# A mixer whose first three units run on x times the norm weights, with the parameters loaded in two transfers

### Which function is being tuned?

```python
def rms_norm(x, w, eps=NORM_EPS):
    y = x * lax.rsqrt(jnp.mean(x * x, axis=-1, keepdims=True) + eps)
    return y * w

def hybrid_mixer(hn, ...):
    proj = hn @ w_in
    (gdn_qkv, gdn_z, gdn_b, gdn_a, s5_u, lru_x, lru_y,
     ret_q, ret_k, ret_v, ret_g, gate_logits) = split_in(proj)
...
def reference(x, ...):
    for l in range(DEPTH):
        x = x + 0.5 * swiglu(rms_norm(x, ffn1_norm[l]), ffn1_w_gate[l], ffn1_w_up[l], ffn1_w_down[l])
        x = x + hybrid_mixer(rms_norm(x, mix_norm[l]), positions, w_in[l], ...)
        x = x + 0.5 * swiglu(rms_norm(x, ffn2_norm[l]), ffn2_w_gate[l], ffn2_w_up[l], ffn2_w_down[l])
    return rms_norm(x, final_norm)
```

### Which lines change?

The high and low parts of x times the mixer's norm weights go to buffers of their own (xrh, xrl) while the last products of the first feed-forward block are still added to x, and ba, qkv0 and qkv1 run on them (`LATE_PROJ`). The sums of the norm stand between the tiles of the first halves of ba and qkv0, and the inverse is spread at the start of qkv0's second half, into two banks: one for VectorE to scale the 8 tiles for the units from qkv2 on, one that ScalarE copies to `invb`. The results of ba, qkv0 and qkv1 are multiplied by `invb` when VectorE takes them from their banks; before, ScalarE copied them. VectorE prepares the low parts of the weight pieces of lx and ly ahead of the decay and the rows made from it. The parameters come in two transfers in each layer, the matrices apart; in the first layer behind pieces 5 and 14, and the constants behind piece 24 instead of 16. The core of the diff:

```diff
@@ -145,7 +147,7 @@
 
 
 MAIN = ([(f"gu1_{m}", "dve") for m in range(MF)] + [(f"dn1_{j}", "dve") for j in ("0", "1", "2", "3a", "3b")]
-        + [("invm", "dve")] + [(n, "act") for n in PROJ] + [(f"g{i}", "act") for i in range(16)]
+        + [(n, "dve" if n in LATE_PROJ else "act") for n in PROJ] + [(f"g{i}", "act") for i in range(16)]
         + [(f"mg{m}{ab}", "dve") for m in range(KD) for ab in "ab"] + [(f"wo{i}", "dve") for i in ("0", "1", "2", "3a", "3b")]
         + [(f"gu2_{m}", "dve") for m in range(MF)] + [(f"dn2_{j}", "dve") for j in ("0", "1", "2", "3a", "3b")])
 LEVEL_UNITS = [()] + [("xy",)] * (LEVELS - 2) + [("ty",)]
...
@@ -282,6 +284,7 @@
         ropec, ropes = two("ropec", 1)[:, 0, :], two("ropes", 1)[:, 0, :]
         mx_sq = big[:, 32 * P:40 * P].rearrange("p (k t) -> p k t", k=4)
         turns_a, turns_b = flat8, ret
+        xrh, xrl = two("xrh", KD, dt=F32R, over="ret"), two("xrl", KD, dt=F32R, over="qkv")
         squared = flat8
         s5n = lxp[:, :, 3:]
         go = ly
@@ -293,10 +296,10 @@
         side = Units(SIDE, psum[3:7])
         ybank = psum[7]
         sum_banks = psum[6:8]
-        inv_bank = psum[5]
+        inv_bank, norm_bank = psum[5], psum[4]
 
         once = {n: nc.alloc_semaphore(n) for n in (
-            "small_loads", "masks", "position_load", "x_load", "x_load2", "tables_load", "pre_dve", "remainders",
+            "small_loads", "masks", "position_load", "x_load", "x_load2", "tables_load", "remainders",
             "squares_in", "squares_added", "sums_in", "rms_in", "inv_in", "pre_act", "pre_pool", "fin_dve", "fin_pe", "stored",
             "raw0", "raw1", "raw2", "high", "low_dve", "low_pool", "part", "main", "main_dve", "main_act", "side", "side_dve", "side_act", *PER_LAYER)}
         per_layer = {}
@@ -422,15 +425,18 @@
             for i in range(max(Now.layer * NP, RAW_SLOTS), (Now.layer + 1) * NP):
                 sp.wait_ge(*low_ready(i - RAW_SLOTS))
                 sp.dma_start(slot(raw, i), weight_piece(i)).then_inc(once[f"raw{i % RAW_SLOTS}"], 16)
-                if i == 10:
-                    sp.dma_start(par[:, NORMS:], layer_params(0)[:, NORMS:]).then_inc(S("par"), 16)
-                if i == 16:
+                if i == 5:
+                    sp.dma_start(par[:, NORMS:MATS], layer_params(0)[:, NORMS:MATS]).then_inc(S("par"), 16)
+                if i == 14:
+                    sp.dma_start(par[:, MATS:], layer_params(0)[:, MATS:]).then_inc(once["par_mats"], 16)
+                if i == 24:
                     sp.dma_start(cst[:, EARLY:], consts[:, EARLY:]).then_inc(once["tables_load"], 16)
                 if Now.layer + 1 < DEPTH and i == piece_at("dn2_0.0"):
                     sp.wait_ge(*since("hh", MF + MF // 2))
-                    sp.wait_ge(*since("scaled", 2 * KD))
+                    sp.wait_ge(*since("scaled", 3 * KD))
                     Now.layer += 1
-                    sp.dma_start(par[:], layer_params(Now.layer)).then_inc(S("par"), 16)
+                    sp.dma_start(par[:, 0:MATS], layer_params(Now.layer)[:, 0:MATS]).then_inc(S("par"), 16)
+                    sp.dma_start(par[:, MATS:], layer_params(Now.layer)[:, MATS:]).then_inc(once["par_mats"], 16)
                     Now.layer -= 1
 
         def tensor_layer(pe):
...
@@ -496,6 +495,8 @@
                 wh, wl = piece(f"{unit}.{o}")
                 if unit.startswith("wo"):
                     high, low = mgh, mgl
+                elif unit in LATE_PROJ:
+                    high, low = xrh, xrl
                 else:
                     high, low = xh, xl
                 for k in range(KD):
@@ -527,13 +528,17 @@
 
             def late_inverse(f):
 
-                if f == 2:
+                if f == "m":
+                    pe.wait_ge(*since("inv_rms", 1))
+                elif f == 2:
                     pe.wait_ge(*since("inv_rms", 2))
                 elif Now.layer:
                     pe.wait_ge(*since("inv_rms", 0))
                 else:
                     pe.wait_ge(once["inv_in"], 1)
                 for j in range(2):
+                    if f == "m":
+                        mm(norm_bank[:, j * P:(j + 1) * P], inv_rms[:, j:j + 1].to_broadcast([P, P]), ident, start=True, stop=True)
                     last = mm(inv_bank[:, j * P:(j + 1) * P], inv_rms[:, j:j + 1].to_broadcast([P, P]), ident, start=True, stop=True)
                 last.then_inc(once["inverse"], 1)
 
...
@@ -561,7 +566,7 @@
 
             def ffn(f, which_after):
                 units = [f"gu{f}_0", f"gu{f}_1"]
-                scaled = lambda k: since("scaled", KD * (f - 1) + k + 1)
+                scaled = lambda k: since("scaled", 2 * KD * (f - 1) + k + 1)
                 if f == 2:
                     first_two(units, scaled, 0, early={6: lambda: late_sums(1)}, mid={2: lambda: late_inverse(2)})
                 elif Now.layer:
@@ -601,16 +606,17 @@
             if not Now.layer:
                 pe.wait_ge(once["small_loads"], 16)
                 keep_busy(24)
-            ffn(1, 0)
-            keep_busy(3)
-            pe.wait_ge(*since("inv_rms", 1))
-            inverse_norms("m")
-
-            first_two(["ba", "qkv0"], norm_tile, 7)
-            for unit in PROJ[2:8]:
+            ffn(1, None)
+            first_two(["ba", "qkv0"], lambda k: since("scaled", KD + k + 1), 0,
+                      early={5: lambda: late_sums(0)}, late={0: lambda: late_inverse("m")})
+            pair("qkv1")
+            half("qkv2", 0, {k: lambda k=k: pe.wait_ge(*norm_tile(k)) for k in range(KD)})
+            half("qkv2", 1)
+            for unit in PROJ[4:8]:
                 pair(unit)
 
             pe.wait_ge(S("par"), 16)
+            pe.wait_ge(*since("par_mats", 16))
             pe.wait_ge(once["tables_load"], 16)
             pe.wait_ge(S("lru_conv"), 1)
             xc = tmpA
@@ -921,12 +927,14 @@
                     if tiles.start == 7:
                         A(scratch, eps_col, ACT.Sqrt)
                     act.wait_ge(S("main_dve"), main.taken(unit))
+                    if which == 0:
+                        high_scaled(xrh, "nm", range(tiles.start, tiles.stop))
                     if which == 1:
-                        high_scaled("n2", range(tiles.start, tiles.stop))
+                        high_scaled(xh, "n2", range(tiles.start, tiles.stop))
                     if which == 2 and Now.layer + 1 < DEPTH:
                         Now.layer += 1
                         act.wait_ge(S("par"), 16)
-                        high_scaled("n1", range(tiles.start, tiles.stop))
+                        high_scaled(xh, "n1", range(tiles.start, tiles.stop))
                         Now.layer -= 1
                     A(squared[:, tiles, :], x[:, tiles, :], ACT.Square).then_inc(S("squares"), 1)
                     if unit == "dn1_2" and not Now.layer:
@@ -934,18 +942,15 @@
                         A(ropes, tmpD[:, 0, :], ACT.Sin)
                         A(ropec, tmpD[:, 1, :], ACT.Sin).then_inc(once["pre_act"], 1)
 
-            def high_scaled(wname, ks):
+            def high_scaled(dst, wname, ks):
 
                 for k in ks:
-                    A(xh[:, k, :], x[:, k, :], ACT.Identity, scale=par_(wname, k, k + 1)).then_inc(S("xh"), 1)
-
-            def high_inputs(norm):
+                    A(dst[:, k, :], x[:, k, :], ACT.Identity, scale=par_(wname, k, k + 1)).then_inc(S("xh"), 1)
+
+            def high_inputs():
 
                 for k in range(KD):
-                    if k < KD - 1:
-                        act.wait_ge(*since("xf", k + 1))
-                    else:
-                        act.wait_ge(S("main_dve"), main.taken(f"inv{norm}"))
+                    act.wait_ge(*since("xf", k + 1))
                     A(xh[:, k, :], flat8[:, k, :], ACT.Copy).then_inc(S("xh"), 1)
                     if k % 4 == 3:
                         split_to(split[0] + 1)
...
@@ -1035,30 +1040,39 @@
             if not Now.layer:
                 stack_masks()
             squares(0)
+            split_to(split[0] + 1)
             rms(0)
-            high_inputs("m")
+            split_to(split[0] + 1)
+            copy_inverse(2)
+            high_inputs()
 
 
             split_to(piece_at("qkv1.0") + 1)
-            act.wait_ge(S("main"), main.ready("ba"))
-            A(tmpB[:, 0, :], main.bank("ba")[:, 0:SEQ], ACT.Identity, bias=par_("dtb")).then_inc(S("main_act"), 1)
-            act.wait_ge(S("main_act"), main.taken("ba"))
+            act.wait_ge(S("main_dve"), main.taken("ba"))
+            link(A(tmpB[:, 0, :], tmpB[:, 0, :], ACT.Identity, bias=par_("dtb")))
             link(A(tmpF[:, 0, :], tmpB[:, 0, :], ACT.Abs))
             split_to(piece_at("qkv1.1") + 1)
             link(A(tmpF[:, 0, :], tmpF[:, 0, :], ACT.Exp, scale=-1.0))
-            split_to(piece_at("qkv2.0") + 1)
+            split_to(piece_at("lx.0") + 1)
             A(tmpF[:, 1, :], tmpF[:, 0, :], ACT.Ln, bias=1.0).then_inc(S("ln1p"), 1)
```

(74 more changed lines are left out.)

### What does the profiler show before the change?

One profiled execution on the slowest core, in us unless ns is written; L12 is line 12 of the kernel. 1 busy time (PEld: TensorE's weight loads), 2 busy tenths in 40 slices (PEclk: granted clock), 3 DMA queues, 4 the chain that ended last, 5 costly groups with the idle time before them and its releaser, 6 DMA issues. The chain is left out here.

```text
span 1333.0 us, 27445 instructions
## 1 busy us (share of the span) xinstructions
PE 1301.6 (98%) x11728; PEld 1266.9 (95%) x11728; DVE 930.6 (70%) x1435; ACT 659.6 (49%) x953; POOL 230.0 (17%) x183
## 2 busy tenths in 40 slices
PE   8999999999999999999999999999999999999997
PEld 8899999998888999999999999999978899999997
DVE  5788675896857866666658885567788588566654
ACT  6544646753234464444455446477422455544542
POOL 1000011004834610000100000100166263000000
PEclk9999999999999999999999999999999999999999
DMA  5655564544132556556545555545422345455562
GB/s 196 239 170 198 188 195 140 173 155 132 65 127 95 168 174 197 187 188 228 190 159 190 190 184 195 176 152 166 159 96 73 120 141 185 160 186 187 181 216 91
DMA packets 61465, 220.24 MB, mean 165 GB/s; under 512 B 6944, under 2 KB 7200, under 8 KB 60960
## 3 DMA queue, kind: packets, MB, share of 16 engines
q1 hardware_dynamic: 61344, 218.50, 49.6%
HBM read 217.42 MB, written 1.05 MB: 164 GB/s over the span
## 5 line engine op out<-in xcount | busy, mean ns | idle before, releaser
L447 PE MATMUL bank<-xh,whi 128*128 128x256 f32 x2256 | 638.4, 283 | 8.6 <-DVE wlo L1303 7.5
L448 PE MATMUL bank<-xl,whi 128*128 128x256 f32 x2256 | 631.2, 280 | 0.0
L449 PE MATMUL bank<-xh,wlo 128*128 128x256 f32 x2256 | 630.9, 280 | 0.0
L1303 DVE TENSOR_TENSOR wlo<-raw,whi 128x1024 fp32r<-128x1024 f32 (+1 forms) x384 | 469.2, 1245 | 229.3 <-ACT whi L905 227.9
L905 ACT ACTIVATE whi<-raw 128x1024 fp32r<-128x1024 f32 (+1 forms) x414 | 419.8, 1035 | 176.6 <-PE bank L449 98.1
L447 PEld LDWEIGHTS bank<-xh,whi 128*128 128x128 f32 x2256 | 425.1, 188 | 15.5 <-issue 8.4
L448 PEld LDWEIGHTS bank<-xl,whi 128*128 128x128 f32 x2256 | 425.2, 188 | 0.2
L449 PEld LDWEIGHTS bank<-xh,wlo 128*128 128x128 f32 x2256 | 425.0, 188 | 0.0
L449 PE MATMUL bank<-hh,wlo 128*128 128x256 f32 x704 | 197.0, 280 | 0.0
L447 PE MATMUL bank<-hh,whi 128*128 128x256 f32 x704 | 196.7, 279 | 0.0
L448 PE MATMUL bank<-hl,whi 128*128 128x256 f32 x704 | 196.6, 279 | 0.0
(11 more groups left out here) (366 smaller groups left out, 1445.8 us busy)
## 6 DMA issues: line engine op xcount, KB each, us to landing
raw<-weights SPq DMA_DIRECT2D x350, 512.0 KB, 3.8
raw<-weights SPq DMA_DIRECT2D x64, 448.0 KB, 4.0
cst<-consts SPq DMA_DIRECT2D x1, 1088.0 KB, 8.2
par<-params SPq DMA_DIRECT2D x1, 1072.5 KB, 8.7
par<-params SPq DMA_DIRECT2D x1, 1060.5 KB, 9.5
x<-x_in SPq DMA_DIRECT2D x2, 512.0 KB, 7.7
y_out<-ret SPq DMA_DIRECT2D x4, 256.0 KB, 2.3
ropec<-positions SPq DMA_DIRECT2D x1, 128.0 KB, 8.7
```

Source lines behind the costliest of these rows:

```text
L447: mm(out, w[0], a[0], start=start, stop=False)
L448: mm(out, w[0], a[1], start=False, stop=False)
L449: return mm(out, w[1], a[0], start=False, stop=stop)
L1303: V.tensor_tensor(slot(wlo, i), slot(raw, i), r32(slot(whi, i)), ALU.subtract).then_inc(S("low_dve"), 1)
```

### How long did it take before?

| | |
|---|---|
| Device time, median of 3 runs | 1333.11 us (1332.14 to 1333.88) |
| Device time of the profiled execution | 1334.75 us |
| Span in the profile | 1333.0 us |
| TensorE (PE) busy | 1301.6 us, 98% |
| VectorE (DVE) busy | 930.6 us, 70% |
| ScalarE (ACT) busy | 659.6 us, 49% |
| GpSimd (POOL) busy | 230.0 us, 17% |
| Granted TensorE clock, mean | 0.996 of full speed |
| Read from HBM | 217.42 MB, 164 GB/s with the writes |

### What did the forecast say?

TensorE, busy 98% of the span, was taken to bound the kernel. Saving 2 x 1.5 us in the mixers plus 2.5 us at the parameters, 5.5 us, gave 1333.1 - 5.5 = 1327.6 us, range 1321.5 to 1332.5.

### Did it help?

New time over old: 0.9981, so close to no change.

The changed kernel takes 1330.43 us, median of 20 runs, against 1333.01 us before, also 20 runs: 2.6 us less, ratio 0.9981 with a 95% interval of 0.9973 to 0.9989. The prediction was 1327.6 us, 5.5 us less. The measured time lies in the range that was given with it; a change within 0.2%, which 0.9981 is, had been given a chance of 0.18. One execution of the changed kernel took 1402.83 us at a granted clock of 0.85 and one of the kernel before 3975.65 us; the ratio leaves both out. The profiled execution of the changed kernel took 1330.66 us with a span of 1328.9 us.

The account below looks back on a forecast made before the run.

Parts of the forecast that it names:

- 2.5 us from the parameters: First layer's parameter load: an early, small transfer removes VectorE's 2.57 us wait ahead of TensorE's 3.25 us wait; 2.5 us, once.
- The hole: TensorE's 5.4 us gap per layer between first feed-forward block and mixer: closing it saves 3.9 us per layer at most.
- What is kept: From the mixer's earlier start, after TensorE waits at the gated recurrence's convolution or for low parts: 1.5 us per layer.

### Why was the prediction wrong: the mixer saves, the parameters don't?

**The main cause of the outcome.** The gain comes from the mixer's first three units starting without the finished norm. From the first feed-forward block's down products to the gated recurrence's matmuls TensorE took 110.86 us in each layer before and 107.6 to 107.7 us after, 3.2 us less; the same with the mixer's part of the change alone (107.64 us in both layers), while with the parameters' part alone it stayed at 110.86 us. With the mixer's part alone the kernel took 0.9987 of the time before (0.9975 to 0.9999), with the parameters' part alone 1.0004 (0.9993 to 1.0015), and with both 0.9981 (0.9973 to 0.9989).

Of the 3.2 us, 2.1 to 2.2 us lie behind the last down product (48.37 us before, 46.15 to 46.25 us after), and some 0.4 us come from the norm's sums, which no longer stand between the down products. The other 0.6 us come from the pace of the 528 down products themselves, one every 0.117 instead of 0.118 us. The pace isn't shown to be the change's: it was the slower one in all four such stages of the two traces with the old mixer, and in four of twelve with the new one. Its cause stays open.

**The step that failed: 2.5 us from the parameters.** I took TensorE's 3.25 us wait at 45 us as caused by VectorE's 2.57 us wait for the parameter transfer, and counted most of it as saved. With only the transfer split and moved the kernel became no faster. Behind VectorE's wait lay another one: with the parameters long there, VectorE waits 1.49 us for ScalarE instead, which loads a table (1.28 us) and takes exponentials of the parameters, and TensorE still waits 1.51 us for the low part that follows. The trace of the kernel before showed it, as ScalarE waited only 1.15 us for the same transfer, its table load running meanwhile:

```profile
38.94 1.28 ACT L1015 ACT_TABLE_LOAD   x1
41.38 0.21 ACT L1015 ACTIVATE small<-par 128x8 f32<-128x8 f32 x1 [1.15 <-DMA par<-params]
```

From VectorE's last instruction ahead of the parameter arithmetic to that low part (start to start) it took 5.36 us before, 4.21 or 4.22 us in all six traces with the split, earlier transfer, and 4.46 us with the mixer changed and the transfer as before. So the transfer held this chain up by 1.1 us in one execution, where it took 9.5 us to land, and by 0.2 us in another, where it took 7.3 us. TensorE's wait there was still 0.65 to 2.29 us in the six traces with the early transfer, so one execution's 3.25 us could not be priced as saved.

**The hole: right.** I put its closing at 3.9 us per layer at most. The first product of the mixer now comes 0.12 us instead of 5.5 us behind the last one of the feed-forward block, and the sums and the spread of the inverse cost 0.8 us each, so 3.8 us are closed. Some 2.2 us of them are left at the recurrence's matmuls, mostly because of a new wait of 1.5 us at the projection unit su (0.25 us before).

**What is kept: about the size forecast, in part by luck.** I kept 1.5 us per layer, since the later norm would make TensorE wait at the recurrence's convolution or for low parts queued between the convolutions. The second half came true, 1.53 us ahead of su in each layer. The convolution was no limit: it ended 0.6 us ahead of its matmuls. With one low part of su made ahead of the convolution's first pass the kernel was no faster than the change (0.9996 of the time before, 0.9984 to 1.0008): the wait came back as 0.32, 0.65 and 0.30 us at su and the recurrence, so VectorE's and ScalarE's chain behind the norm sets the pace there, not one badly placed instruction. The 2 x 1.5 us are within the interval of the mixer's part alone (0.1 to 3.3 us), but more than 1.5 us came through this stage and part of it was lost in the next, which the sum had left out.

**What I had left out: the stages behind.** From the transpose of the mixer's row vectors to its merge, the stage that holds the state space, the mixer's part alone took 159.91 us in the first layer and 162.82 us in the second, against 159.4 and 159.3 us for the old mixer at full clock. Less some 1.4 us for one stretch at half clock in the second, that is 0.5 and 2.1 us given back, about TensorE's new waits for low parts at the projection unit rv and the first gate unit (0.6 us, and 0.4 + 1.4 us). With VectorE making the low parts of the gate earlier the wait moved to the next use of VectorE's chain (0.52 and 1.25 us), and the stage was no shorter at the same time at half clock. So 2 x 3.2 - 0.5 - 2.1 = 3.8 us at full clock, or 2.6 us without the quicker pace of the down products.

**The clock.** In the profiled execution the changed kernel spent 3.4 and 10.2 us at half clock in these stages, and the kernel before 3.4 us and none. A stretch of 3.4 us cost 1.28 and 1.46 us where the same code ran with and without it. These are single executions; over all executions the mean granted clock was 0.9937 after the change (19 executions) and 0.9948 before (29, measured beside the experiments), an estimate of 0.0011 x 1329 = 1.5 us lost. With the mixer's part alone it was 0.9944 (12 executions), which makes it 0.5 us. So the clock would take the 3.8 us to between 2.3 and 3.3 us and the 2.6 us to between 1.1 and 2.1 us, beside 2.6 us measured (1.5 to 3.6 by the interval). How much of what remains belongs to the clock, to the pace of the down products and to the spread of single executions (about 1.8 us, one standard deviation) stays open. The run that was to price the clock, with the state space's waits filled, overfilled them and took 1.005 of the time before. Part of the spread has nothing to do with the mixer: up to the first down product five traces of the same code took 138.8 to 140.9 us, and the kernel before 143.2 us, so the two profiled spans (1333.0 and 1328.9 us) don't show the gain either.

### What carries over to other kernels?

When a serial norm ahead of a block is bypassed, count what the engine behind it saves only up to the next place where that engine meets the others' chains; here some 2.2 of 3.8 us per layer arrived at the first such place, and 0.5 to 2.1 us were lost in the next stage. Before a wait for a transfer is priced as removable, look at what the other engines do anyway in that time (here a table load of 1.28 us, and small arithmetic in front of the next piece), and don't sum a wait that only one execution shows (3.25 us in one, 0.65 to 2.29 us in others with the transfer out of the way). An instruction moved ahead on an engine whose chain sets the pace moved the wait and did not remove it, in both reorderings tried here.

### What did the runs show of the hardware?

I had not expected that the same 2.0 us wait of TensorE, at the same place in the same code, is followed by half clock in one layer and by full clock in the other, and the other way round in the next kernel with the same mixer: 160.72 and 159.31 us for that stage before, 159.44 and 160.77 us with only the parameters moved. What decides it stays open. And a matmul of the 128 x 128 identity in 32-bit floats is two matmul instructions, 3.84 / 16 = 0.24 us each, as long as two products of 128 x 256 in the rounded format, which start 0.12 us apart.
